# Giving the experts' last block its own code, and spreading four weight splits over three places

## The chip, the cores and the metric

The kernel runs on one core of a Trainium2 chip. A core has a matrix engine (TensorE, PE in the rows), a vector engine (VectorE, DVE), a scalar engine (ScalarE, ACT), GpSimd (POOL), and SyncE (SP), which here only issues weight transfers. Each engine works through its own list of instructions in order, and the lists are tied by semaphores. The metric is the device time of one execution in microseconds; lower is better.

## The reference, cut to what matters

Two transformer-like blocks work in float32 on 256 tokens of width 1024. The first ends with a mixture of 32 experts, each token going to four. The second has four layers; layer 0 is a gated short convolution followed by a SwiGLU network.

```python
x = first_block(...)              # mixer, attention, then moe_ffn (32 experts, top 4)
# moe_ffn, for each block of rows that belong to one expert:
g = xb @ w_gate[e] + b_gate[e];  u = xb @ w_up[e] + b_up[e]
act = minimum(g, 7) * sigmoid(1.702 * g) * (clip(u, -7, 7) + 1)
y[row_tok] += (act @ w_down[e] + b_down[e]) * row_w
# end of the first block, start of the second
x = x + gt_f * rms_norm(ff, ffn_post_g)
for i in range(4):
    hn = _rms(x, g[0])            # layer 0: conv mixer: three products of hn with conv_w_in
    x = x + _rms(m, g[1]);  x = x + _rms(swiglu(_rms(x, g[2])), g[3])
```

## The kernel before, in words

**Weights.** All weights pass through a ring of 12 slots of 1 MB each (a "piece"). SyncE waits until a slot has been read and issues the next transfer into it. One block of an expert takes 12 pieces: slots 0 to 3 for the gate, 4 to 7 for the up projection, 8 to 11 for the down projection. A block has room for 64 rows; with the experts that get more rows there are 34 blocks for these inputs, and the number is read from the table `nblk` while the kernel runs.

**The experts' loop.** TensorE does block 0 in straight code and then loops over the others. Within a turn it makes the gate and up products (`hidden`, line 847), picks the rows of the *next* block out of the tokens (`gather`, line 824), adds the result of the block before into the output (`scatter`, line 881), turns the gathered rows (`turn_gathered`, line 832) and the activations (`turn_act`, line 855), spreads the routing weights (`spread`, line 861) and makes the down product (`down`, line 871). ScalarE copies the result of `down` out of PSUM into `y_tok` (line 1436); VectorE makes the activation and the matrix `sel_t` that says where the rows go. Every turn gathers for the next one, the last turn included, where no block follows. After the loop `last_scatter` (line 889) adds the last block's result.

**The second block.** Its weights are used as two numbers of a shorter format, a high and a low part. ScalarE copies a piece to its high part (`late_first`, line 1450), VectorE subtracts it from the piece to get the low part (`late_second`, `low_part`, line 429), and TensorE then makes three products per pair of operands (lines 530 to 532). Pieces 0 to 5 of the second block go into ring slots 0 to 5 as the last expert block frees them; piece 6 and all later ones wait until TensorE has read the piece six before. `AHEAD = 4` says that the splits run four pieces ahead of the products.

**Between the two.** After its last copy to `y_tok`, ScalarE splits pieces 0 to 3, loads a function table, squares the result (`result_norm`, line 1470), and helps to form the next layer's input (`next_input`, line 1507 with `x_square`, line 1483, and `x_rstd`, lines 1488 and 1489). VectorE has the four low parts in its list ahead of `add_result`, which multiplies and adds the result (lines 1673 and 1679). TensorE turns the new x (line 950), then starts layer 0.

**Layer 0's products.** They come as 12 pairs (`late_pair`), 48 matmuls each. Pair n needs the low part of piece n, and it writes a PSUM bank that pair n-2 used: so it waits until VectorE has read pair n-2 (`stage_read`). After pair 0 TensorE spreads the factor `rstd` (`spread_rstd`, line 958), ScalarE copies it out (line 1514), and only then goes on with `late_first` of piece 4; VectorE needs the factor for its reading of pair 0. In VectorE's list the low part of piece n+4 stands ahead of the reading of pair n. Nothing but the order of the code decides what runs first on an engine.

## Time and profile before

| what | us |
|---|---|
| median of 3 runs | 2473.42 |
| lowest and highest of them | 2473.08, 2481.01 |
| the profiled execution's own time | 2478.84 |
| its span in the trace | 2477.0 |
| mean granted TensorE clock in it | 0.985 of full |

| engine | busy us | share of the span |
|---|---|---|
| TensorE, matmul | 2331.9 | 94% |
| VectorE | 1046.7 | 42% |
| ScalarE | 691.7 | 28% |

The experts' stage reads 422 GB/s from memory throughout; the second block reads less than half of that. The place of the change is the seam between the two, from about 1285 us to 1350 us of the span. In the rows below the first number is the start in us from the span's start, the second how long the merged group took; "x4" is how many instructions it holds, and the bracket tells how long the engine had been idle and what ended that. The names in front of and behind "<-" are the tiles written and read. Two instructions that follow each other on ScalarE or VectorE overlap a little, so a start minus the start before is the better price of one.

### The profile page before, as it was taken

The page shows a single profiled execution, that of the slowest core. Times are in us where ns is not written, and L with a number is a line of the kernel's source. Part 1 is how long each engine was busy: PE and PEld are TensorE (multiplying, and loading weights), DVE is VectorE, ACT ScalarE, POOL GpSimd, SP SyncE. Part 2 cuts the span into 40 slices and gives each one's busy share as a digit, 9 for nine tenths or more (in the row PEclk, how much of TensorE's full clock was granted, in tenths as well). Part 3 has the DMA queues.
Part 4 walks back from the last instruction along what each step waited for, and adds up shares of the span by engine and source line. Part 5 has one row for each costly group of instructions (what it writes and reads, how often), then busy time and mean ns, then how long its engine had stood idle before and what let it go on. Part 6 is the DMA issues. An engine that isn't in the chain of part 4 may idle for free.

```text
span 2477.0 us, 34062 instructions
## 1 busy us (share of the span) xinstructions
PE 2331.9 (94%) x13529; PEld 1582.1 (64%) x13529; DVE 1046.7 (42%) x1497; ACT 691.7 (28%) x945; POOL 4.9 (0%) x6
## 2 busy tenths in 40 slices
PE   7999899999999999999997999979999899999999
PEld 5677633333333333333335989969989789999998
DVE  7774231111111111111115765556565465576654
ACT  2121311100101001001004353454353444354443
POOL 0000000000000000000000000000000000000000
PEclk9999999999999999999998999989999999999999
DMA  8456389999999999999995555535545145544452
GB/s 358 148 210 238 147 327 422 422 422 422 422 422 421 422 422 422 422 422 422 422 422 232 184 188 183 187 134 191 186 175 190 69 163 186 185 179 163 180 185 100
DMA packets 97344, 682.20 MB, mean 275 GB/s; under 512 B 10692, under 2 KB 13528, under 8 KB 15224
## 3 DMA queue, kind: packets, MB, share of 16 engines
q1 hardware_dynamic: 94560, 673.36, 68.5%
q10 hardware_dynamic: 2712, 7.82, 0.9%
q8 instruction: 53, 0.87, 0.1%
q14 instruction: 19, 0.16, 0.0%
HBM read 680.00 MB, written 1.13 MB: 275 GB/s over the span
## 4 chain that ended last, share of the span: by engine, by line
PE 63%; DMA 30%; DVE 3%; ACT 2%; issue 1%; SPq 1%; ACTq 0%; DVEq 0%
DMA ring<-in_w_exp 28%; PE psum L530 13%; PE psum L531 13%; PE psum L532 13%; PE psum L847 8%; PE psum L598 3%; PE psum L699 2%; PE psum L871 2%; PE psum L737 1%; DMA ring<-in_w_ffn 1%; DVE arena L1679 1%; DMA ring<-in_w_ada 1%; DVE h L1673 1%; ACT ring_parts L1450 1%; PE psum L568 1%
## 5 line engine op out<-in xcount | busy, mean ns | idle before, releaser
L530 PE MATMUL psum<-x_parts,ring_parts 128*128 128x256 f32 x1920 | 546.1, 284 | 3.3 <-DVE arena_parts L1679 3.3
L429 DVE TENSOR_TENSOR ring_parts<-ring,ring_parts 128x2048 fp32r<-128x2048 f32 x181 | 414.3, 2292 | 309.9 <-ACT ring_parts L1450 305.2
L531 PE MATMUL psum<-arena_parts,ring_parts 128*128 128x256 f32 x1920 | 544.6, 284 | 0.0
L532 PE MATMUL psum<-x_parts,ring_parts 128*128 128x256 f32 x1920 | 544.5, 284 | 0.0
L847 PE MATMUL psum<-ring,arena 128*64 128x512 f32 x2176 | 487.9, 596 | 51.0 <-DMA ring<-in_w_exp 50.9
L847 PEld LDWEIGHTS psum<-ring,arena 128*64 128x64 f32 x2176 | 159.4, 136 | 338.3 <-issue 338.3
L530 PEld LDWEIGHTS psum<-x_parts,ring_parts 128*128 128x128 f32 x1920 | 369.4, 192 | 6.8 <-issue 5.4
L531 PEld LDWEIGHTS psum<-arena_parts,ring_parts 128*128 128x128 f32 x1920 | 369.4, 192 | 1.4
L1450 ACT ACTIVATE ring_parts<-ring 128x2048 fp32r<-128x2048 f32 x181 | 342.5, 1905 | 97.6 <-DMA ring<-in_w_mix 52.1
L532 PEld LDWEIGHTS psum<-x_parts,ring_parts 128*128 128x128 f32 x1920 | 369.1, 192 | 0.0
L1676 DVE TENSOR_SCALAR arena<-psum 128x512 f32<-128x512 f32 x68 | 47.1, 692 | 660.3 <-ACT arena L1428 452.0
L871 PE MATMUL psum<-ring,arena 128*64 128x512 f32 x1088 | 241.0, 595 | 0.0
L532 PE MATMUL psum<-ring_parts,arena_parts 128*128 128x512 f32 (+1 forms) x592 | 208.3, 352 | 0.0
L530 PE MATMUL psum<-ring_parts,arena_parts 128*128 128x512 f32 (+1 forms) x496 | 178.4, 360 | 0.0
L871 PEld LDWEIGHTS psum<-ring,arena 128*64 128x64 f32 x1088 | 75.1, 137 | 161.7 <-issue 160.9
L531 PE MATMUL psum<-ring_parts,arena_parts 128*128 128x512 f32 (+1 forms) x496 | 178.2, 359 | 0.0
L532 PEld LDWEIGHTS psum<-ring_parts,arena_parts 128*128 128x128 f32 x592 | 111.9, 189 | 15.3
L1397 ACT ACTIVATE arena<-psum 128x512 f32<-128x512 f32 x35 | 20.9, 598 | 351.4 <-PE psum L824 351.4
L1673 DVE TENSOR_TENSOR arena<-psum,rstd_x 128x512 f32<-128x512 f32 x112 | 77.1, 688 | 73.8 <-PE psum L532 73.8
L530 PEld LDWEIGHTS psum<-ring_parts,arena_parts 128*128 128x128 f32 x496 | 93.7, 189 | 12.7
L531 PEld LDWEIGHTS psum<-ring_parts,arena_parts 128*128 128x128 f32 x496 | 93.7, 189 | 12.2
L1436 ACT ACTIVATE arena<-psum 128x512 f32<-128x512 f32 x34 | 20.4, 599 | 237.8 <-PE psum L871 237.8
(272 smaller groups left out, 1952.8 us busy)
## 6 DMA issues: line engine op xcount, KB each, us to landing
ring<-in_w_exp SPq DMA_DIRECT2D x408, 1024.0 KB, 23.0
ring<-in_w_ffn SPq DMA_DIRECT2D x132, 1024.0 KB, 4.8
ring<-in_w_mix SPq DMA_DIRECT2D x49, 1024.0 KB, 4.8
ring<-in_w_ada SPq DMA_DIRECT2D x24, 1024.0 KB, 6.4
ring<-in_w_in SPq DMA_DIRECT2D x16, 1024.0 KB, 10.1
arena<-gain_scratch ACTq DMA_DIRECT2D x10, 512.0 KB, 3.7
ring<-in_w_out SPq DMA_DIRECT2D x4, 1024.0 KB, 4.9
ring<-in_w_attn SPq DMA_DIRECT2D x2, 1024.0 KB, 4.9
```

Of the source, the lines that this page charges most:

```text
L429: return engine.tensor_tensor(ring_parts[:, s, :], ring[:, s, :], ring_parts[:, RAW + s, :], ALU.subtract)
L530: mm(out, w[0], a[0], start=start, stop=False, **more)
L531: mm(out, w[0], a[1], start=False, stop=False, **more)
L532: return mm(out, w[1], a[0], start=False, stop=stop, **more)
L568: last = mm(psum[32 * k:32 * k + 32, bank, :], cond[:, 4 * half + k:4 * half + k + 1].broadcast_to([P, 32]), ring[:, slot, k * 512:(k + 1) ...
L598: last = mm(halves(n % 2)[:, m, :], blocks_of(slot)[:, m * KC + k, :], src[:, k, :], start=k == 0, stop=k == KC - 1)
L699: last = mm(halves(0)[:, m, :], blocks_of(slot)[:, m * KC + k, :], h[:, k, :], start=k == 0, stop=k == KC - 1)
L847: last = mm(psum[side(half), bank, :], hg[:, k, n, :], w[half][:, k * HALF:(k + 1) * HALF], start=False, stop=n == 1 and k == 3, skip_grou ...
L871: last = mm(psum[side(half), 7, :], act_t[:, f % 4, f // 4, :], w[:, (2 * k + half) * HALF:(2 * k + half + 1) * HALF], start=f == 0, stop= ...
L1450: go(ring_parts[:, RAW + s, :], ring[:, s, :], ACT.Copy).then_inc(late_high, 1)
L1673: return v.tensor_tensor(out, a, b, op)
L1676: return v.tensor_scalar(out, a, s1, s2, op0, op1)
```

## The change

The last block is taken out of the experts' loop on TensorE, ScalarE and VectorE (a second entry of `nblk` holds the loop's new end), and written again behind it without the gather, the turning of gathered rows, the selection and the two copies for a next block. ScalarE's table load moves ahead, into that last block. Of the four splits of second-block weights that stood behind the last copy to `y_tok`, one (`EARLY = 1`) now stands ahead of that copy; one stands where the first `x_square` was, ahead of forming layer 0's input, and both squares follow that; two stand behind `next_input`. The low parts on VectorE move alike.

```diff
 AHEAD = 4
+EARLY = 1
...
-            with pe.Fori(1, blocks) as b:
+            final = pe.value_load(nblk[0:1, 1:2], min_val=E - 1, max_val=E + EXTRA - 1)
+            with pe.Fori(1, final) as b:
...
+            pe.wait_ge(sem("hg_ready"), blocks)
+            pe.wait_ge(sem("picked_ready"), blocks)
+            pe.wait_ge(sem("sel_t_ready"), final)
+            pe.wait_ge(sem("act_t_ready"), final)
+            hidden(0, final)
+            hidden(1, final)
+            scatter(final)
+            turn_act(final)
+            spread(final)
+            down(final)
             pe.wait_ge(sem("sel_t_ready"), blocks)
             last_scatter(blocks)
...
             act.wait_ge(sem("tables"), 1)
             blocks = act.value_load(nblk[0:1, 0:1], min_val=E, max_val=E + EXTRA)
-            with act.Fori(0, blocks) as b:
+            def expert_gate(b):
                 act.wait_ge(pieces, b * EXPERT_PIECES + (N_PRE + GATE_DONE))
                 go(e_s, psum[:, 4, :], ACT.Sigmoid, scale=ALPHA).then_inc(sem("e_s_ready"), 1)
-                gathered_out(b + 1)
+
+            def expert_turned(b):
                 act.wait_ge(sem("act_turned"), b + 1)
                 go(act_t, psum[:, 5, :].rearrange("p (m h c) -> p m h c", h=2, c=CAP), ACT.Copy
                    ).then_inc(sem("act_t_ready"), 1)
-                turned_out(b + 1)
+
+            def expert_result(b):
                 act.wait_ge(pieces, b * EXPERT_PIECES + (N_PRE + EXPERT_PIECES))
                 act.wait_ge(sem("scatter_done"), b + 1)
                 go(y_tok, psum[:, 7, :], ACT.Copy).then_inc(sem("y_tok_ready"), 1)
+
+            final = act.value_load(nblk[0:1, 1:2], min_val=E - 1, max_val=E + EXTRA - 1)
+            with act.Fori(0, final) as b:
+                expert_gate(b)
+                gathered_out(b + 1)
+                expert_turned(b)
+                turned_out(b + 1)
+                expert_result(b)
...
-            for n in range(AHEAD):
+            expert_gate(final)
+            expert_turned(final)
+            act.preload_act_table_set("natural_log_exp_and_others")
+            for n in range(EARLY):
                 late_first(n)
+            expert_result(final)
             load_gain(1)
-            act.preload_act_table_set("natural_log_exp_and_others")
             at["result"] = at["x_norm"] = at["turned"] = 0
...
             def next_input(scales, bank, spread):
 
                 at["turned"] += 1
-                x_square(0)
+                if at["turned"] == 1:
+                    late_first(EARLY)
+                else:
+                    x_square(0)
                 for c in range(KC):
                     act.wait_ge(sem("xt_turned"), 4 * at["turned"] - 1 + c // 4)
...
                     go(h2[0][:, c, :], halves(bank, 4)[:, place_of(c), :], ACT.Copy, scale=scales[:, c:c + 1]
                        ).then_inc(sem("late_h_high"), 1)
+                if at["turned"] == 1:
+                    x_square(0)
                 x_square(1)
                 x_rstd()
                 next_gains()
...
@@ -1518,6 +1548,9 @@
                 n = LAYER_AT[layer]
                 if layer in (0, 3):
                     next_input(g2[:, 4 * layer, :], 4, 5)
+                    if layer == 0:
+                        for i in range(EARLY + 1, AHEAD):
+                            late_first(i)
                     for j in range(4):
                         for i in range(3):
                             late_first(n + 3 * j + i + AHEAD)
...
-            ts(nblk[:], end_[:, E - 1:E], float(E), None, ALU.add).then_inc(sem("tables"), 1)
+            ts(nblk[:, 0:1], end_[:, E - 1:E], float(E), None, ALU.add)
+            ts(nblk[:, 1:2], end_[:, E - 1:E], float(E - 1), None, ALU.add).then_inc(sem("tables"), 1)
...
+            final = dve.value_load(nblk[0:1, 1:2], min_val=E - 1, max_val=E + EXTRA - 1)
+            with dve.Fori(0, final) as b:
+                moe.before, moe.n = b * MOE_STEPS, 0
+                e_next = expert_of(b + 1)
+                expert_gate(b)
+                dve.wait_ge(sem("gathered"), b + 1)
+                select(b + 1, e_next)
+                expert_product(b)
+                expert_places(b)
                 pick(bass.ds(e_next, 1))
                 dve.wait_ge(sem("sel_t_ready"), b + 1)
                 assert moe.n == MOE_STEPS, moe.n
+            moe.before, moe.n = final * MOE_STEPS, 0
+            expert_gate(final)
+            expert_product(final)
+            expert_places(final)
+            assert moe.n == MOE_STEPS, moe.n
+            dve.wait_ge(sem("sel_t_ready"), blocks)
...
                 at["h"] += KC
+                if at["h"] == KC:
+                    late_second(EARLY)
                 dve.wait_ge(sem("x_rstd"), rstd_count())
                 for t in range(TT):
                     last = ts(spread_t[:, t, :], ident, rstd_t[:, t:t + 1], None, ALU.mult)
...
-            for n in range(AHEAD):
+            for n in range(EARLY):
                 late_second(n)
...
                 else:
                     c0 = 0 if layer == 0 else 1
                     next_input(g2[:, 4 * layer, :], 4)
+                    if layer == 0:
+                        for i in range(EARLY + 1, AHEAD):
+                            late_second(i)
                     w = pa("conv_w", 2, 3, KC)
                     v.memset(up[:, :, PADW - 1:PADW], 0.0)
```

ScalarE at the seam. Before, from the last turn of the loop on (line 1436 is the copy to `y_tok`, 1450 a split, 1411 the transfer of a gain row; the table load and `result_norm` follow):

```order
L1436 ACTIVATE arena<-psum 128x512 [waits scatter_done,pieces_read]
L1426 REGISTER_ALU
L1426 COMPARE_AND_BRANCH
L1447 ISA [waits late_weights_in0]
L1450 ACTIVATE ring_parts<-ring 128x2048 [waits pieces_read]
L1447 REGISTER_ALU [waits late_weights_in1]
L1450 ACTIVATE ring_parts<-ring 128x2048 [waits pieces_read]
L1447 REGISTER_ALU [waits late_weights_in2]
L1450 ACTIVATE ring_parts<-ring 128x2048 [waits pieces_read]
L1447 REGISTER_ALU [waits late_weights_in3]
L1450 ACTIVATE ring_parts<-ring 128x2048 [waits pieces_read]
L1411 DMA arena<-gain_scratch 128x1024
```

After, from the last copy of the activations to the first square of the result (1444 the activations, 1472 a split, 1450 the copy to `y_tok`, 1423 the gain row, 1495 the square):

```order
L1444 ACTIVATE arena<-psum 128x512 [waits act_turned]
L1476 ACT_TABLE_LOAD
L1469 ISA [waits late_weights_in0]
L1472 ACTIVATE ring_parts<-ring 128x2048 [waits pieces_read]
L1448 REGISTER_ALU
L1450 ACTIVATE arena<-psum 128x512 [waits scatter_done,pieces_read]
L1423 DMA arena<-gain_scratch 128x1024
L1495 ACTIVATE ada_sum,stats<-psum 128x512 [waits out_done]
```

One split and the table load stand ahead of `y_tok`, and the split waits for its piece; behind `y_tok` the squares follow at once. The second split stands behind `result_norm`, ahead of the input's eight copies.

ScalarE behind `next_input`, after the change (1544 copies the spread factor):

```order
L1544 ACTIVATE rstd_x<-psum 128x256 [waits rstd_spread]
L1469 REGISTER_ALU [waits late_weights_in2]
L1472 ACTIVATE ring_parts<-ring 128x2048 [waits pieces_read]
L1469 REGISTER_ALU [waits late_weights_in3]
L1472 ACTIVATE ring_parts<-ring 128x2048 [waits pieces_read]
L1469 REGISTER_ALU [waits late_weights_in4]
L1472 ACTIVATE ring_parts<-ring 128x2048 [waits pieces_read]
L1469 REGISTER_ALU [waits late_weights_in5]
L1472 ACTIVATE ring_parts<-ring 128x2048 [waits pieces_read]
L1472 ACTIVATE ring_parts<-ring 128x2048 [waits late_pieces_read,late_weights_in0]
```

Four splits in a row stand there, and a fifth that waits for TensorE; before it were two and the one that waits.

VectorE behind the input's low parts. Before (1679 the low part of the input, 1676 `spread_t`, 429 a weight's low part, 1673 the reading of a pair):

```order
L1679 SCALAR_TENSOR_TENSOR arena_parts<-psum,par,x_parts 128x256 [waits late_h_high] x8
L1676 TENSOR_SCALAR lnv<-con,stats 128x128 [waits x_rstd]
L1676 TENSOR_SCALAR lnv<-con,stats 128x128
L2207 MEMSET arena 128x8
L2208 MEMSET arena 128x8
L429 TENSOR_TENSOR ring_parts<-ring,ring_parts 128x2048 [waits late_weights_high,rstd_x_ready,dve_steps]
L1673 TENSOR_TENSOR arena<-psum,rstd_x 128x512 [waits late_pieces_read]
L429 TENSOR_TENSOR ring_parts<-ring,ring_parts 128x2048 [waits late_weights_high]
```

After (the same work on lines 1712, 1709, 430 and 1706):

```order
L1712 SCALAR_TENSOR_TENSOR arena_parts<-psum,par,x_parts 128x256 [waits late_h_high] x8
L430 TENSOR_TENSOR ring_parts<-ring,ring_parts 128x2048 [waits late_weights_high]
L1709 TENSOR_SCALAR lnv<-con,stats 128x128 [waits x_rstd]
L1709 TENSOR_SCALAR lnv<-con,stats 128x128
L430 TENSOR_TENSOR ring_parts<-ring,ring_parts 128x2048 [waits late_weights_high] x2
L2260 MEMSET arena 128x8
L2261 MEMSET arena 128x8
L430 TENSOR_TENSOR ring_parts<-ring,ring_parts 128x2048 [waits late_weights_high,rstd_x_ready,dve_steps]
L1706 TENSOR_TENSOR arena<-psum,rstd_x 128x512 [waits late_pieces_read]
L430 TENSOR_TENSOR ring_parts<-ring,ring_parts 128x2048 [waits late_weights_high]
```

One low part moved in ahead of `spread_t`, and two ahead of the clearing of `up`; with the one that was there already, three low parts stand ahead of the first reading of a pair.

TensorE, the second half of a block, from the last weights of `hidden` to the first of `down`. Before, in the loop, the last turn included (824 `gather`, 881 `scatter`, 832 `turn_gathered`, 855 `turn_act`, 861 `spread`, 871 `down`):

```order
L847 MATMUL psum<-ring,arena 64x512 x7
L931 REGISTER_ALU
L824 MATMUL psum<-arena 64x512 [waits sel_ready]
L824 MATMUL psum<-arena 64x512 x3
L881 MATMUL psum<-arena 128x512 [waits y_tok_ready]
L881 MATMUL psum<-arena 128x512 x3
L832 MATMUL psum<-con,arena 128x128 [waits g_tok_ready]
L832 MATMUL psum<-con,arena 128x128 x3
L855 MATMUL psum<-con,arena 128x128 [waits act_ready]
L855 MATMUL psum<-con,arena 128x128 x3
L861 MATMUL psum<-arena 128x512 [waits gate_read]
L836 REGISTER_ALU [waits act_t_ready]
L871 MATMUL psum<-ring,arena 64x512 [waits weights_in8]
```

In the last block after the change (882 `scatter`, 856 `turn_act`, 862 `spread`, 872 `down`):

```order
L848 MATMUL psum<-ring,arena 64x512 x7
L882 MATMUL psum<-arena 128x512 [waits y_tok_ready]
L882 MATMUL psum<-arena 128x512 x3
L854 REGISTER_ALU
L856 MATMUL psum<-con,arena 128x128 [waits act_ready]
L856 MATMUL psum<-con,arena 128x128 x3
L862 MATMUL psum<-arena 128x512 [waits gate_read]
L837 REGISTER_ALU [waits act_t_ready]
L872 MATMUL psum<-ring,arena 64x512 [waits weights_in8]
```

`gather` and `turn_gathered` are gone from the last block, with the waits for `sel_ready` and `g_tok_ready`.

## Rows read from the trace of the kernel before

**Rows 1.** The page: the chain that ended last, by line, share of the span.

```profile
DMA ring<-in_w_exp 28%; PE psum L530 13%; PE psum L531 13%; PE psum L532 13%; PE psum L847 8%; PE psum L598 3%; PE psum L699 2%; PE psum L871 2%; PE psum L737 1%; DMA ring<-in_w_ffn 1%; DVE arena L1679 1%; DMA ring<-in_w_ada 1%; DVE h L1673 1%; ACT ring_parts L1450 1%; PE psum L568 1%
```

**Rows 2.** Timeline of TensorE, the last expert block: start, us, what.

```profile
1301.31 3.65 PE L847 MATMUL psum<-ring,arena 128*64 128x512 f32 x16 [1.32 <-DMA ring<-in_w_exp]
1304.77 1.92 PE L824 MATMUL psum<-arena 128*64 128x512 f32 x8
1306.61 1.99 PE L881 MATMUL psum<-arena 64*128 64x512 f32 x8
1308.53 0.66 PE L832 MATMUL psum<-con,arena 128*128 128x128 f32 x4
1309.03 0.60 PE L855 MATMUL psum<-con,arena 128*128 128x128 f32 x4
...
1310.61 7.09 PE L871 MATMUL psum<-ring,arena 128*64 128x512 f32 x32
1318.48 1.99 PE L889 MATMUL psum<-arena 64*128 64x512 f32 x8 [0.79 <-ACT arena L1436]
```

**Rows 3.** Timeline of ScalarE from the last copy to y_tok.

```profile
1317.74 0.60 ACT L1436 ACTIVATE arena<-psum 128x512 f32<-128x512 f32 x1 [6.99 <-PE psum L871]
1318.24 3.70 ACT L1450 ACTIVATE ring_parts<-ring 128x2048 fp32r<-128x2048 f32 x2
...
1326.84 0.60 ACT L1470 ACTIVATE ada_sum<-psum 128x512 f32<-128x512 f32 x1
...
1328.94 0.20 ACT L1478 ACTIVATE stats<-stats 128x1 f32<-128x1 f32 x1
...
1334.97 0.84 ACT L1507 ACTIVATE x_parts<-psum,par 128x256 fp32r<-128x256 f32 x2 [2.07 <-PE psum L950]
...
1339.00 1.05 ACT L1483 ACTIVATE arena<-arena 128x1024 f32<-128x1024 f32 x1
...
1340.50 0.20 ACT L1489 ACTIVATE stats<-stats 128x2 f32<-128x2 f32 x1
...
1343.88 0.39 ACT L1514 ACTIVATE rstd_x<-psum 128x256 f32<-128x256 f32 x1 [3.17 <-PE psum L958]
1344.16 3.71 ACT L1450 ACTIVATE ring_parts<-ring 128x2048 fp32r<-128x2048 f32 x2
```

**Rows 4.** Timeline of VectorE, from the four low parts to reading pair 0.

```profile
1320.17 8.90 DVE L429 TENSOR_TENSOR ring_parts<-ring,ring_parts 128x2048 fp32r<-128x2048 f32 x4 [7.91 <-ACT ring_parts L1450]
...
1330.30 1.41 DVE L1679 SCALAR_TENSOR_TENSOR arena<-h,stats,arena 128x512 f32<-128x512 f32 x2
...
1346.20 2.29 DVE L429 TENSOR_TENSOR ring_parts<-ring,ring_parts 128x2048 fp32r<-128x2048 f32 x1 [4.94 <-ACT ring_parts L1450]
1348.41 0.68 DVE L1673 TENSOR_TENSOR arena<-psum,rstd_x 128x512 f32<-128x512 f32 x1
```

**Rows 5.** Timeline of TensorE: pair 0's first matmul, and the factor's spread behind it.

```profile
1336.11 0.55 PE L530 MATMUL psum<-x_parts,ring_parts 128*128 128x256 f32 x1 [0.38 <-DVE arena_parts L1679]
...
1343.24 0.61 PE L958 MATMUL psum<-lnv,con 128*128 128x128 f32 x4
```

**Rows 6.** Timeline of SyncE: the transfer that waits until pair 1 is read.

```profile
1349.64 0.33 SPq L493 DMA_DIRECT2D ring<-in_w_mix  x1
```

**Rows 7.** Line 493: the transfer of second-block piece 0, issue and landing.

```profile
L493 SPq DMA_DIRECT2D ring<-in_w_mix x1: 342/342/342, 1291.9 to 1291.9; - x1
DMA to landing us min/median/max: 21.7/21.7/21.7
```

**Rows 8.** Windows: busy us (x instructions) by engine, granted clock, DMA share, GB/s.

```profile
1321.00:1331.00 10.00, 0.00 (x0) 0.00 (x0) 9.96 (x8) 9.74 (x17) 0.00 (x0) 0.72 0.46 190
```

**Rows 9.** Timeline of TensorE: the same two places, layer 0's feed-forward input.

```profile
1436.83 0.55 PE L530 MATMUL psum<-x_parts,ring_parts 128*128 128x256 f32 x1 [0.38 <-DVE arena_parts L1679]
...
1443.18 0.60 PE L958 MATMUL psum<-lnv,con 128*128 128x128 f32 x4
```

**Rows 10.** Timeline of TensorE: block 0 of the experts, straight code.

```profile
318.15 7.09 PE L847 MATMUL psum<-ring,arena 128*64 128x512 f32 x32
```

12 lines of the change are left out of this document (5 added, 7 removed).

## The prediction

> **What bounds the kernel now.** I read the chain of waits by line first. The reader is to see two regimes in it: the experts' weights coming in (28% of the span), and the three products of the second block (13% each) [rows 1]. Then the timeline of TensorE at the seam. In the last expert block its last weights are still waited for (1.32 us idle, ended by a transfer) [rows 2], so until 1301.31 the transfers set the time and nothing that the change does inside the loop can be gained. From 1301.31 on there is no expert weight to wait for, and every step is one of a chain through three engines. It ends where layer 0's pairs run without a gap. A piece of work that leaves this chain is worth its full time.
>
> The windows show how the chain stands: from 1321 to 1331 TensorE does nothing, VectorE is busy 9.96 and ScalarE 9.74 of 10 us, and the granted clock falls to a mean of 0.72 [rows 8]. What fills them are four splits and four low parts (from 1318.24, and 8.90 us from 1320.17) [rows 3, 4].
>
> **The last block.** TensorE starts `gather` at 1304.77 and `scatter` at 1306.61, so `gather` takes 1.84 us; `turn_gathered` takes 1309.03 - 1308.53 = 0.50 [rows 2]. Both go: 2.34 us. `down` starts at 1310.61 - 2.34 = 1308.27, and the copy to `y_tok`, which follows the start of `down` by 1317.74 - 1310.61 = 7.13, could start at 1315.40. ScalarE has the split of piece 0 ahead of it. Piece 0 was issued at 1291.93 and landed 21.7 us later, at 1313.6 [rows 7]; a split takes 1.85 us from start to start (3.70 for two) [rows 3], so the copy starts at 1315.48. The split costs 0.08 us here, and it could cost up to what piece 0 lands later. `last_scatter` starts 0.74 us behind (1318.48 - 1317.74), at 1316.22 instead of 1318.48: 2.26 us gained.
>
> The bookkeeping ahead of the loop (one more register load on three engines, one small VectorE operation) and the changed loop ends lie beside transfers that are waited for. I cost them at nothing; with no cover they would be tenths of a us.
>
> **From the last scatter to layer 0's input.** The first square needs the first of four regions of `last_scatter`: its second pass starts some 0.2 us in and a 512-column pass ends about 0.6 later, so 1317.06. Before it was 1326.84 [rows 3]: 9.78 us. ScalarE has its factor ready 2.1 us after the first square (1328.94 - 1326.84). On VectorE the only low part left starts when the split is done (1313.6 + 1.93, the step from 1318.24 to 1320.17) and ends, after 2.29, at 1317.8, together with the first square. The second product must wait for the second square, so the first update of x starts at about 1319.6, against 1330.30 before [rows 4]. From there to the first copy of the input it was 1334.97 - 1330.30 = 4.67 us, which is all dependence. I call that copy S: 1324.27 instead of 1334.97, 10.7 us earlier. The second split runs meanwhile on ScalarE, from about 1321.4 to 1323.3: hidden, with 1 us to spare.
>
> **From the input to the factor.** Pair 0 starts 1.14 us after S (1336.11 - 1334.97) [rows 3, 5]. Now two things can hold the spread of the factor. By TensorE: pair 0 took 7.13 us with the clock low at its start [rows 5] and 6.35 at the same place of the feed-forward [rows 9], so S + 7.5 to S + 8.3. By the factor: it was ready at 1340.50 + 0.2 = S + 5.7; the square moved behind the copies adds 1.17 (the 1.05 of line 1483 and its read-out), S + 6.9. VectorE's low part 1 starts when the input is done, at S + 4.65, and ends at S + 6.9 too; the diagonal takes 0.5: ready at S + 7.5. I take S + 7.6, 1331.87, against 1343.24: 11.4 us earlier. This is where the gain is largest.
>
> **What is late next.** Splits 2 and 3 and their low parts now stand behind the factor. ScalarE begins them 0.92 us after the spread (1344.16 - 1343.24). VectorE begins its low part 2.04 after that (1346.20 - 1344.16), and makes three in a row, at 2.22 each (8.90 / 4), before it reads pair 0; before it was one. ScalarE makes a split in 1.85, so VectorE is the slower. The reading takes 0.68, and clearing `up` and the signals 0.2. Sum: 0.92 + 2.04 + 3 x 2.22 + 0.68 + 0.2 = 10.5 us after the spread, at 1342.35. Pair 2 needs the bank that this reading frees. Pair 1 will have ended long before. From the spread of before to the transfer that waits for pair 1 are 1349.64 - 1343.24 = 6.4 us [rows 5, 6]: about 0.35 of spread, 5.85 of pair (48 matmuls of 0.122) and 0.2 of signal. So it ends at 1331.87 + 6.2 = 1338.1. So TensorE, which had no gap there, waits 4.3 us. Queued behind it is everything: TensorE works in order. Before, pair 2 began at 1343.24 + 6.2 = 1349.45. It begins at 1342.35 now: **7.1 us earlier**, not 11.4.
>
> From pair 2 on I see nothing more that is late. Low part 5 and the reading of pair 1 end 2.9 us after pair 2 begins, low part 6 2.2 us later, both within its 5.85 us. The reading of pair 2 follows pair 2 as before, and from there the second block goes as it did, only earlier.
>
> **Sum.** 2.26 + 7.52 (9.78 - 2.26) + 0.92 (to S) + 0.67 (to the factor) - 4.3 (the new wait) = 7.1 us. The profiled execution took 2478.84, so its like would take 2471.7. The median of the runs is 5.4 us below it; the same difference taken from 2473.42 gives 2466.3, and I say 2466.5. The unknowns at either end: if TensorE's clock stays at its full level over the seam, S is 0.5 us earlier and the gain 7.7; if pair 0 takes its 7.13 us again, the spread is at S + 8.3 and the gain 6.4.
>
> TensorE's idle in the seam was over 10 us [rows 8], with the clock fallen before its end. The gap shrinks, but a wait of 4.3 us appears between pairs 1 and 2. The Trainium skill (TensorE: Matmul & The Clock Gate, HAM oscillation) has it that a wait between groups of matmuls lets the clock fall, so that the next group starts slow: a rule against this change, and the first rival below.
>
> **The rivals.**
>
> *The clock falls in the new wait.* It fell before, in the pause that began at 1320.5 (1318.48 + 1.99) [rows 2, 8], and pair 0 then took 7.13 us, the feed-forward's first 6.35, where a pair at the full level takes 5.85 [rows 5, 9]: 0.5 to 1.3 us. So pair 2 would pay 0.5 to 1.3 us, gain 6.2, 2467.3. Against it: the wait is less than half of the old pause, and dense pairs stand on both sides of it. If it held in full at the top of its price, the gain would be 5.8 us, still not a loss.
>
> *The wait for pair 0's bank does not bind.* If VectorE were quicker through the three low parts, or the order did not matter, the 11.4 us at the spread would be kept: 2462.0. For it: the splits' pieces have all landed. Against it: three times 2.22 in a strict order cannot be less than 6.66.
>
> *Slower: the new straight code stalls.* TensorE leaves its loop near 1288 instead of 1318, with the transfer queue full: weight transfers issued there took 21.7 us to land [rows 7]. If the fetch of the code behind the loop had to stand in that queue, the last block would begin about 1309 instead of 1288. Its gate and up products take 2 x 7.5, so the second half would start near 1324 instead of 1304.77: 19 us late, less the 7.1: 12 us slower, 2485. It decides from a stall of some 9 us (1.3 us are covered by the wait for weights). Against it: block 0 is straight code too and ran its 32 matmuls in 7.09 us, as inside the loop [rows 10, 2], and `last_scatter` behind the old loop's end began 0.14 us after the copy to `y_tok` ended. The Trainium skill (Runtime: NRT & Kernel Launch, Instruction fetch mechanics) says that code is fetched ahead page by page over a queue of its own, and that only a taken branch out of the window stalls; by that rule leaving a loop by falling through costs nothing.
>
> **How the numbers follow.** The forecast (gain 6.4 to 7.7) gets 0.66, the clock rival 0.18, the kept gain 0.09, the slow rival 0.07. The measurement of this kernel can tell about 0.3%, 7.4 us, from no change; the forecast lies just inside it. The runs of before spread over 8 us with the median near the lowest, so a later median is more likely high. Of the forecast's cases I give 0.42 to more than 7.4 us, of the clock rival's 0.2, of the kept gain all: 0.28 + 0.04 + 0.09 = 0.41 faster. Slower 0.07, the same 0.52. The range reaches to the kept gain below, 2461.5, and above to a gain of nearly nothing by a high median, 2473.5.
>
> **What would show it.** Right: no idle over 0.3 us on TensorE between `hidden` and `last_scatter` but for the copy; `down` starting 3.3 us after the second weights of `hidden` end; the first square about 1317; TensorE idle 4 to 4.5 us between pairs 1 and 2, ended by VectorE's reading of pair 0; the same distance from pair 2 to the end. Wrong: an idle before the last block's first matmul (the slow rival), `y_tok` waiting on the split for over 0.5 us (piece 0 later than 1314), or matmuls of pair 2 at twice 0.12 us (the clock).

## The result, and the profile after it

The changed kernel took 2474.07 us, median of 20 executions (2470.75 to 2478.05). The kernel before, executed as often beside it, took 2479.12 (2473.08 to 2484.98). The ratio is 0.9982, with a 95% interval of 0.9975 to 0.9988: faster by 4.5 us (3.0 to 6.2); the two medians differ by 5.05. The forecast was 7.1 us faster, 2466.5, from a range of 2461.5 to 2473.5; the time lies 0.6 us above that range. Two things put it there, and they are kept apart below. The gain was smaller by 2.6 us. And the median from which it was taken off, 2473.42 of three executions, was 5.7 us below that of the twenty. Either alone would have left the time inside the range.

The page of the changed kernel, its span, its first part and its chain:

```profile
span 2474.0 us, 34026 instructions
PE 2331.7 (94%) x13517; PEld 1583.1 (64%) x13517; DVE 1047.1 (42%) x1493; ACT 690.4 (28%) x943; POOL 4.9 (0%) x6
PE 63%; DMA 29%; DVE 4%; ACT 2%; issue 1%; SPq 1%; ACTq 0%; DVEq 0%
```

Busy times and chain are those of before [rows 1] within 1%: a change of two thousandths can't be read from them. It is read from the timeline of the seam. TensorE in the changed kernel (start, length, engine, line, tiles, count, and in brackets the idle time ahead with what ended it):

```profile
1302.06 3.65 PE L848 MATMUL psum<-ring,arena 128*64 128x512 f32 x16 [1.32 <-DMA ring<-in_w_exp]
1305.64 1.99 PE L882 MATMUL psum<-arena 64*128 64x512 f32 x8
1307.56 0.65 PE L856 MATMUL psum<-con,arena 128*128 128x128 f32 x4
1309.20 7.09 PE L872 MATMUL psum<-ring,arena 128*64 128x512 f32 x32
1317.14 1.99 PE L890 MATMUL psum<-arena 64*128 64x512 f32 x8 [0.85 <-ACT arena L1450]
1326.51 0.55 PE L531 MATMUL psum<-x_parts,ring_parts 128*128 128x256 f32 x1 [0.32 <-DVE arena_parts L1712]
1333.45 0.60 PE L970 MATMUL psum<-lnv,con 128*128 128x128 f32 x4
...
1343.83 0.58 PE L531 MATMUL psum<-x_parts,ring_parts 128*128 128x256 f32 x1 [4.02 <-DVE arena L1706]
...
1349.12 0.41 PE L531 MATMUL psum<-x_parts,ring_parts 128*128 128x256 f32 x1
1349.33 0.37 PE L532 MATMUL psum<-arena_parts,ring_parts 128*128 128x256 f32 x1
...
1350.01 0.28 PE L531 MATMUL psum<-x_parts,ring_parts 128*128 128x256 f32 x1
1350.13 0.28 PE L532 MATMUL psum<-arena_parts,ring_parts 128*128 128x256 f32 x1
```

The first row is the last wait for expert weights; it answers to the row at 1301.31 of before [rows 2]. `gather` and the small turn are gone: the scatter (L882) is followed by `turn_act` (L856) directly. `down` (L872) starts 7.14 us after the weights, where it was 9.30 in before. L970 spreads the factor. The row at 1343.83 is the first matmul of pair 2: it waited 4.02 us for VectorE, and the last four rows show that its matmuls were still 0.21 apart at 1349.12, and 0.12 from about 1349.6.

The other two engines at the seam, ScalarE and VectorE of the changed kernel:

```profile
1314.60 1.91 ACT L1472 ACTIVATE ring_parts<-ring 128x2048 fp32r<-128x2048 f32 x1 [4.45 <-PE psum L872]
1316.41 0.58 ACT L1450 ACTIVATE arena<-psum 128x512 f32<-128x512 f32 x1
1318.27 0.60 ACT L1495 ACTIVATE ada_sum<-psum 128x512 f32<-128x512 f32 x1 [1.27 <-PE psum L890]
1322.66 1.90 ACT L1472 ACTIVATE ring_parts<-ring 128x2048 fp32r<-128x2048 f32 x1
1325.37 0.84 ACT L1535 ACTIVATE x_parts<-psum,par 128x256 fp32r<-128x256 f32 x2 [0.82 <-PE psum L962]
1334.37 9.10 ACT L1472 ACTIVATE ring_parts<-ring 128x2048 fp32r<-128x2048 f32 x5
...
1336.31 4.49 DVE L430 TENSOR_TENSOR ring_parts<-ring,ring_parts 128x2048 fp32r<-128x2048 f32 x2 [3.51 <-ACT ring_parts L1472]
1340.88 2.29 DVE L430 TENSOR_TENSOR ring_parts<-ring,ring_parts 128x2048 fp32r<-128x2048 f32 x1
1343.09 0.68 DVE L1706 TENSOR_TENSOR arena<-psum,rstd_x 128x512 f32<-128x512 f32 x1
...
1352.36 0.69 DVE L1706 TENSOR_TENSOR arena<-psum,rstd_x 128x512 f32<-128x512 f32 x1 [3.59 <-PE psum L533]
```

L1472 is a split, L1450 the copy to `y_tok`, L1495 the first square, L1535 the input's copies, L430 a low part, L1706 the reading of a pair's bank. Three low parts stand ahead of the reading of pair 0 at 1343.09, and that reading is what the pair 2 of the rows above waited for. The last row is the reading of pair 2. The count x5 of L1472 is splits 2 to 6 in a row.

The windows around the new wait (length, busy time and count by engine, then the granted clock):

```profile
1340.00:1342.00 2.00, 0.00 (x0) 0.00 (x0) 1.97 (x4) 2.00 (x2) 0.00 (x0) 1.00 0.63 115
1342.00:1343.00 1.00, 0.00 (x0) 0.00 (x0) 1.00 (x1) 1.00 (x1) 0.00 (x0) 0.84 0.99 410
1344.00:1345.00 1.00, 1.00 (x5) 1.00 (x6) 1.00 (x1) 0.00 (x0) 0.00 (x0) 0.50 0.05 16
1346.00:1348.00 2.00, 2.00 (x11) 2.00 (x11) 2.00 (x2) 0.00 (x0) 0.00 (x0) 0.50 0.03 8
1350.00:1351.00 1.00, 1.00 (x11) 1.00 (x10) 0.00 (x0) 0.00 (x0) 0.00 (x0) 1.00 0.00 0
```

While TensorE stood idle, from 1339.81 to 1343.83, the granted clock fell to half, 1.2 GHz (the mean from 1342 to 1343 is 0.84), and it stayed there until about 1349.4, 5.6 us into a pair without a gap.

**Where the time went.** What lies ahead of the seam and behind it differs from one execution to the next by a few us, so I measure the seam from its own first row, the last weights, over the spread of the factor (L970) to VectorE's reading of pair 2. In before these are 1301.31, 1343.24 [rows 2, 5] and 1355.41; in the changed kernel 1302.06, 1333.45 and 1352.36. The start of pair 2 and its reading in before, on lines 530 and 1673:

```profile
1349.45 0.28 PE L530 MATMUL psum<-x_parts,ring_parts 128*128 128x256 f32 x1
1355.41 0.69 DVE L1673 TENSOR_TENSOR arena<-psum,rstd_x 128x512 f32<-128x512 f32 x1 [1.31 <-PE psum L532]
```

The three distances side by side, in us:

| | weights to spread | spread to reading | sum |
|---|---|---|---|
| before | 41.93 | 12.17 | 54.10 |
| changed | 31.39 | 18.91 | 50.30 |
| difference | -10.54 | +6.74 | -3.80 |

So 10.5 us are gained up to the factor, and 6.7 of them given back in the two pairs behind it: 4.0 as the wait, and 2.6 as slow matmuls (the remaining 0.15 lies between the two). From the reading of pair 2 to the last turns of the program are 1116.52 us, before 1116.50.

### The profile page after: what moved, and what is told of

Its sections match the earlier page's. It is cut to its first block, busy times and chain, and to the rows that moved or that the text cites. A ratio compares the mean times of both kernels' runs of the same rounds, so it can differ in the third digit from the quotient of the medians.

```text
span 2474.0 us, 34026 instructions
## 1 busy us (share of the span) xinstructions
PE 2331.7 (94%) x13517; PEld 1583.1 (64%) x13517; DVE 1047.1 (42%) x1493; ACT 690.4 (28%) x943; POOL 4.9 (0%) x6
## 3 DMA queue, kind: packets, MB, share of 16 engines
HBM read 680.00 MB, written 1.13 MB: 275 GB/s over the span
## 4 chain that ended last, share of the span: by engine, by line
PE 63%; DMA 29%; DVE 4%; ACT 2%; issue 1%; SPq 1%; ACTq 0%; DVEq 0%
DMA ring<-in_w_exp 28%; PE psum L531 13%; PE psum L532 13%; PE psum L533 13%; PE psum L848 8%; PE psum L599 3%; PE psum L700 2%; PE psum L872 2%; PE psum L738 1%; DVE arena L1712 1%; DMA ring<-in_w_ffn 1%; DVE arena L1706 1%; DVE h L1706 1%; ACT ring_parts L1472 1%; PE psum L569 1%
## 5 line engine op out<-in xcount | busy, mean ns | idle before, releaser
L430 DVE TENSOR_TENSOR ring_parts<-ring,ring_parts 128x2048 fp32r<-128x2048 f32 x181 | 414.4, 2291 | 311.8 <-ACT ring_parts L1472 306.8
L1472 ACT ACTIVATE ring_parts<-ring 128x2048 fp32r<-128x2048 f32 x181 | 342.4, 1905 | 104.2 <-DMA ring<-in_w_mix 54.5
L872 PE MATMUL psum<-ring,arena 128*64 128x512 f32 x1088 | 241.0, 595 | 0.0
L872 PEld LDWEIGHTS psum<-ring,arena 128*64 128x64 f32 x1088 | 75.1, 137 | 161.7 <-issue 160.9
L1706 DVE TENSOR_TENSOR arena<-psum,rstd_x 128x512 f32<-128x512 f32 x112 | 77.0, 688 | 75.6 <-PE psum L533 75.6
## 6 DMA issues: line engine op xcount, KB each, us to landing
ring<-in_w_in SPq DMA_DIRECT2D x16, 1024.0 KB, 10.5
```

What stands on the lines that cost most here:

```text
L430: return engine.tensor_tensor(ring_parts[:, s, :], ring[:, s, :], ring_parts[:, RAW + s, :], ALU.subtract)
L872: last = mm(psum[side(half), 7, :], act_t[:, f % 4, f // 4, :], w[:, (2 * k + half) * HALF:(2 * k + half + 1) * HALF], start=f == 0, stop= ...
L1472: go(ring_parts[:, RAW + s, :], ring[:, s, :], ACT.Copy).then_inc(late_high, 1)
L1706: return v.tensor_tensor(out, a, b, op)
```

## The experiments

Theory A, formed from these rows: the gain is the profile's 3.80 us, and the clock, fallen in the new wait, makes pair 2 slow. Its rivals are that the loop's part alone or the splits' part alone is the gain, that the slow matmuls are not the wait's doing, and that something in the straight code costs time. All kernels below were timed against the kernel before. The numbers of the seam come from one profile of each, in the same three places as above.

**The loop's part alone.** All four splits stand where they stood before, and the last block is taken out of the loop:

```
-EARLY = 1
+EARLY = 4
-            act.preload_act_table_set("natural_log_exp_and_others")
+            expert_result(final)
             for n in range(EARLY):
                 late_first(n)
-            expert_result(final)
+            act.preload_act_table_set("natural_log_exp_and_others")
 (and the first input's square ahead of its copies again)
```

> The changed kernel's loops (last block without gather) with the splits and the table load where they were before: four behind the last copy to y_tok. Theory A (the change's gain is the loop's 2.3 us plus what the splits give, cut by a wait of 4.0 us and by a pair 2 at half clock, 2.5 us): the seam moves by 2.3 us as a whole, 2.3 us faster than before (ratio 0.9991), no wait between pairs 1 and 2, pair 2 in 5.85 us. Theory B (the code ahead of and behind the loop costs up to 0.75 us, the offset that the two profiles show at 1302 us): 1.5 us faster (0.9994), with hidden's last weights again later than 1301.3.

Measured: 2477.8 us, ratio 0.9997 (0.9988 to 1.0006). TensorE's spread and VectorE's reading of pair 2 in its profile:

```profile
1304.38 3.65 PE L848 MATMUL psum<-ring,arena 128*64 128x512 f32 x16 [1.31 <-DMA ring<-in_w_exp]
1343.43 0.60 PE L970 MATMUL psum<-lnv,con 128*128 128x128 f32 x4
1355.59 0.69 DVE L1701 TENSOR_TENSOR arena<-psum,rstd_x 128x512 f32<-128x512 f32 x1 [1.31 <-PE psum L533]
```

The spread is 39.05 us behind the weights, 2.88 nearer than in before, and the reading 12.16 behind it, as in before. Of the 2.88, 2.10 stand already at the start of pair 0 (32.70 us behind the weights, 34.80 in before), near the 2.34 of the removed work. The other 0.78 is pair 0 itself, 6.35 us long here and 7.13 in before, and its length changes from one profile to the next without any change of code (see the table below). There is no new wait. The timed gain of 0.7 us is smaller than the profile's, though 2.9 us (0.9988) is still at the end of its interval; the time can't tell theory A from theory B or from no gain.

Theory B, that straight code costs time, is answered for the last block by its own rows. From its first gate matmul (1288.24 in before, 1288.97 in the changed kernel, 1291.29 here) to the last weights are 13.07, 13.09 and 13.09 us. The last weights are late at 1304.38 because the first expert block already began late, at 320.94 and not at 318.15. Of the ten profiles with the straight block, eight have 13.1 to 13.25 us here. In two, with the first split behind the copy and with 30 matmuls again, it was 14.4 and 14.6, with a wait for the last weights of 2.66 and 2.85 us instead of 1.3. What held the weights there stays open, and so does a small cost of the code ahead of the loop: the first expert block's start varies by more than that without any change of code (see below).

**The splits' part, nearly alone.** The old loop with its gather, and three of the four splits in their new places (`EARLY = 1`, and the lines of the change that move `late_first`, `late_second` and the square). The first split stands directly behind the copy to `y_tok`, not ahead of it as in the change, and the table load behind that:

> The loops as before the change, the splits as after it, but the first one directly behind the last copy to y_tok instead of ahead of it, and the table load behind that. Theory A: first square at about 1321.3, the factor's spread about 6.7 us earlier than before (1336.5), then a wait of 4.0 us and a slow pair 2 (8.4 us instead of 5.85): together 0.2 us faster, a ratio of 1.000. Rival C (the slow pair 2 is chance or belongs to the loop change): 2.7 us faster, 0.9989. Rival D (no cost at all behind the spread): 6.7 us faster, 0.9973.

Measured: 2480.27 us, ratio 1.0011 (1.0002 to 1.002). TensorE in its profile, and VectorE's reading of pair 2:

```profile
1301.17 3.65 PE L848 MATMUL psum<-ring,arena 128*64 128x512 f32 x16 [1.32 <-DMA ring<-in_w_exp]
...
1336.62 0.60 PE L959 MATMUL psum<-lnv,con 128*128 128x128 f32 x4
1346.99 0.58 PE L531 MATMUL psum<-x_parts,ring_parts 128*128 128x256 f32 x1 [4.01 <-DVE arena L1682]
1355.60 0.69 DVE L1682 TENSOR_TENSOR arena<-psum,rstd_x 128x512 f32<-128x512 f32 x1 [3.67 <-PE psum L533]
```

The factor is spread 35.45 us behind the weights, 6.5 us earlier than in before. It is of no use: the same wait, 4.01 us, and the same slow pair (reading 18.98 behind the spread) give back 6.8. So the new wait and the slow pair belong to the moved splits and not to the loop, and in these places the splits are worth nothing. This is not the whole of the change's second part: what the first split gains ahead of the copy is measured further below.

**Keep the clock through the wait.** Thirty matmuls fill TensorE between pairs 1 and 2:

```
+                        if layer == 0 and n == 1:
+                            again = two_blocks(at["late"] - 1)
+                            for q in range(30):
+                                k, m = q // 6 % KC, q // 3 % 2
+                                mm(halves(2)[:, m, :], again[0][:, m * KC + k, :], h2[0][:, k, :], ...)
```

> The changed kernel with 30 extra matmuls (operands of pair 1 again, into PSUM bank 2, result unused) between pairs 1 and 2, some 3.6 us in the wait of 4.0. Theory A: the granted clock stays at 1.00, pair 2 starts at the same distance (10.4 us) behind the factor's spread and takes 5.85 instead of 8.4 us: 2.5 us faster than the changed kernel, 7.0 faster than before (0.9972). Rival C (pair 2 is slow for another reason, such as VectorE or ScalarE working beside it): pair 2 stays at 8.4 us, 4.5 us faster than before (0.9982).

Measured: 2474.2 us, ratio 0.9983 (0.9974 to 0.9993). The first matmul of pair 2 in its timeline, VectorE's reading of the pair, and two windows of it:

```profile
1343.92 0.39 PE L531 MATMUL psum<-x_parts,ring_parts 128*128 128x256 f32 x1 [0.41 <-DVE arena L1712]
1349.98 0.69 DVE L1712 TENSOR_TENSOR arena<-psum,rstd_x 128x512 f32<-128x512 f32 x1 [1.12 <-PE psum L533]
```

```profile
1344.00:1345.00 1.00, 1.00 (x9) 1.00 (x10) 1.00 (x1) 0.00 (x0) 0.00 (x0) 1.00 0.16 57
1346.00:1348.00 2.00, 2.00 (x19) 2.00 (x19) 2.00 (x3) 0.00 (x0) 0.00 (x0) 1.00 0.00 0
```

Pair 2 starts as far behind the spread as in the changed kernel (10.37 us), now at the full clock, and its reading is 6.06 us behind its start (1349.98 - 1343.92) where the changed kernel took 8.53 (1352.36 - 1343.83). So the fallen clock costs 2.5 us here, in the profile, and work beside the pair is not what makes it slow. The timed ratio did not show it: the expected 0.9972 lies outside its interval.

**A shorter pause.** The same with fifteen matmuls, so that a pause is left:

> The changed kernel with 15 extra matmuls (result unused) directly behind pair 1, so that the wait ahead of pair 2 is some 2.2 us of idle instead of 4.0. Theory A (pair 2 is slow because TensorE stood still): with the shorter pause the granted clock stays up, pair 2 takes 5.9 us; from the last expert weights to the reading of pair 2 some 48.0 us as with 30 extra matmuls, against 50.3 in the changed kernel; 2.3 us faster than it (ratio to before 0.9973). Rival C (work beside it): 50.3 us, 0.9982.

Measured: 2473.1 us, ratio 0.9972 (0.9960 to 0.9984). The first matmul of pair 2, its reading, and the windows of the pause and of the pair behind it:

```profile
1342.18 0.39 PE L531 MATMUL psum<-x_parts,ring_parts 128*128 128x256 f32 x1 [2.22 <-DVE arena L1712]
1348.24 0.69 DVE L1712 TENSOR_TENSOR arena<-psum,rstd_x 128x512 f32<-128x512 f32 x1 [1.12 <-PE psum L533]
```

```profile
1340.00:1342.00 2.00, 0.00 (x0) 0.00 (x0) 2.00 (x2) 1.83 (x2) 0.00 (x0) 1.00 0.99 406
1344.00:1346.00 2.00, 2.00 (x19) 2.00 (x18) 2.00 (x3) 0.00 (x0) 0.00 (x0) 1.00 0.00 0
```

After an idle time of 2.22 us the clock was at its full level, and the reading of pair 2 was again 6.06 us behind the pair's start. Between pairs 1 and 2 only the pause of 4.02 us cost more than its own length.

**The three together, once more.** The 30 matmuls hadn't shown in the time and the 15 had, so the changed kernel itself and both variants ran again beside each other on one chip:

> The changed kernel itself, unaltered, timed beside the two kernels whose extra matmuls keep the clock, on one chip. Open is whether the slow matmuls of pair 2 cost time or are only a profile's. Theory A (they cost 2.5 us): ratio to the kernel before 0.9982 as before, some 4.5 us, and the two others lower than this one. Theory N (the timed executions do not pay them): all three ratios alike.

> The changed kernel with 30 more matmuls between pairs 1 and 2, whose results are not used (the bank is written again by pair 2). In its first profile the clock stayed at full and the seam was 2.25 us shorter than the changed kernel's, but its ratio was 0.9983. Theory A: 2.25 us less than the changed kernel beside it, a ratio of some 0.9973 if that one has 0.9982. Theory N: the same ratio as the changed kernel, within 0.0004.

> The changed kernel with 15 more matmuls between pairs 1 and 2, results unused, so that the pause is 2.2 us and not 4.0. Theory A: 2.5 us less than the changed kernel beside it, ratio some 0.9972. Theory N: the same ratio as the changed kernel, within 0.0004.

Measured, 12 executions of each: 2477.11 us, ratio 0.9988 (0.9977 to 1.0) for the changed kernel; 2474.62, 0.9988 (0.9978 to 0.9998) with 30; 2473.62, 0.9974 (0.9965 to 0.9983) with 15. The first row is of the changed kernel, the second with 30, the third with 15 matmuls:

```profile
1347.05 0.58 PE L531 MATMUL psum<-x_parts,ring_parts 128*128 128x256 f32 x1 [4.02 <-DVE arena L1706]
```

```profile
1343.61 0.39 PE L531 MATMUL psum<-x_parts,ring_parts 128*128 128x256 f32 x1 [0.43 <-DVE arena L1712]
```

```profile
1346.21 0.39 PE L531 MATMUL psum<-x_parts,ring_parts 128*128 128x256 f32 x1 [2.22 <-DVE arena L1712]
```

All three profiles repeat within 0.3 us what the first ones had: from pair 2's start to its reading 8.24, 6.06 and 6.05 us. The medians are 2.5 and 3.5 us below that of the changed kernel; theory A expected 2.25 and 2.5. The ratios, which are not the quotients of these medians, say so for the 15 matmuls (1.4 thousandths, though the two intervals overlap), but for the 30 they are equal, as theory N has it. So the price of the clock is shown in every profile, and in the time it is supported by one variant and left open by the other.

**Read pair 0 first.** The wait itself goes if VectorE does less ahead of the reading. Only low part 2 stays ahead of the loop over the pairs; none is made ahead of the reading of pair 0 and one each ahead of those of pairs 1 to 3, so that the parts trail the old order by two, and this is caught up with two parts each ahead of the readings of pairs 4 and 5:

```
                     if layer == 0:
-                        for i in range(EARLY + 1, AHEAD):
-                            late_second(i)
+                        late_second(EARLY + 1)
+                    def lows(layer, pair):
+                        first = {0: (), 1: (3,), 2: (4,), 3: (5,), 4: (6, 7), 5: (8, 9)}
+                        return first.get(pair, (pair + AHEAD,)) if layer == 0 else (pair + AHEAD,)
...
-                            late_second(n + 3 * j + i + AHEAD)
+                            for p in lows(layer, 3 * j + i):
+                                late_second(n + p)
```

> The changed kernel with VectorE's low parts 3 and 4 moved behind the reading of pairs 0 and 1 (one low part instead of three ahead of the first reading), and the two that are then owed (6 and 8 a place later each) made up before the readings of pairs 4 and 5. Theory A: pair 2 follows pair 1 without a wait and at the full level: 4.0 + 2.5 = 6.5 us faster than the changed kernel, 11 us faster than before (0.9956). Rival E (VectorE has no slack for what is owed, so the wait only comes back at pair 4 or 5): a wait of 2 to 4 us there, some 5 to 8 us faster than before (0.997 to 0.998).

Measured: 2467.32 us, ratio 0.9954 (0.9940 to 0.9967), the fastest of all. TensorE's spread and VectorE's readings of pairs 0 and 2:

```profile
1299.98 3.65 PE L848 MATMUL psum<-ring,arena 128*64 128x512 f32 x16 [1.33 <-DMA ring<-in_w_exp]
1331.44 0.60 PE L970 MATMUL psum<-lnv,con 128*128 128x128 f32 x4
...
1334.31 2.29 DVE L430 TENSOR_TENSOR ring_parts<-ring,ring_parts 128x2048 fp32r<-128x2048 f32 x1 [3.65 <-ACT ring_parts L1472]
1336.67 0.69 DVE L1706 TENSOR_TENSOR arena<-psum,rstd_x 128x512 f32<-128x512 f32 x1
1343.60 0.69 DVE L1706 TENSOR_TENSOR arena<-psum,rstd_x 128x512 f32<-128x512 f32 x1 [1.24 <-PE psum L533]
```

Pair 0 is read 5.2 us behind the spread (1336.67 - 1331.44), before TensorE has ended pair 1, and it is read behind one low part instead of three. TensorE has no wait in the pairs, not at pairs 4 and 5 either, where the owed parts are made, so rival E is out. The reading of pair 2 is 12.16 us behind the spread, as in before. The seam is 10.48 us shorter than before's, the time 11.4 (8.2 to 14.9, from five executions). This is the experiment that settles the cause: all that the changed kernel gave back, it gave back to the order of three low parts. The split into 4.0 of wait and 2.5 of clock rests on the profiles; the interval of the time would also hold the wait alone.

**The first split behind the copy.** The same kernel, with `expert_result(final)` ahead of the first split:

> The version that reads pair 0 first, with the first split moved from ahead of the copy to y_tok to directly behind it. Theory A (ahead of the copy it costs 0.08 us, since piece 0 lands just in time and ScalarE idles): the first square comes 1.2 to 1.8 us later (the copy 0.1 earlier, the split 1.85 in front of the square, of which the wait for the first region hides 0.5 to 1), so 45 us from the last expert weights to the reading of pair 2 instead of 43.6, 1.4 us slower than that version, ratio to before 0.9960. Rival F (the split ahead of the copy only shifts the wait): 43.6 us, 0.9954.

Measured: 2471.18 us, ratio 0.9968 (0.9956 to 0.9980), 1.4 thousandths above that with the split ahead. The two intervals overlap, so it is the profile that tells them apart. Its seam is 1.94 us longer, all of it ahead of the spread (33.40 against 31.46), and its TensorE row ahead of the layer's input shows why:

```profile
1321.59 1.97 PE L962 MATMUL psum<-con,arena 128*128 128x128 f32 x8 [4.10 <-DVE arena L1712]
```

With the split ahead that wait was 2.44 us. The low part of this split starts later, and the updates of x, queued behind it on VectorE, start 18.98 us behind the weights (1319.46 - 1300.48) instead of 16.92. The copy to `y_tok` gains nothing by it: it starts 14.28 behind the weights, against 14.27. So the split ahead of `y_tok` is free, and behind it costs 1.7 us at this row; the other 0.3 is pair 0, which took 7.36 us at the low clock instead of 7.08.

With this the change adds up. At the start of pair 0, counted from the last weights, the loop's part gives 2.10 us (34.80 to 32.70), the three other splits 6.43 (34.80 to 28.37), and the first split ahead of the copy 1.66 (26.04 to 24.38): 10.19, where the changed kernel has 10.35 (34.80 to 24.45). These are the starts of pair 0 at 1336.11 in before, 1337.08 with the loop alone, 1329.54 with the splits, 1324.36 with read first, 1326.52 in this kernel and 1326.51 in the changed one, each less its own last weights. The wait and the slow pair take 6.7 to 6.8 of it. By these numbers, as an estimate, a good half of the remaining 3.80 us is the loop's, and the rest is the first split's.

**Keep the clock over the whole seam.** Seven further matmuls, five behind the last scatter and two between the turns, on top of read first:

> The version that reads pair 0 first, with 5 extra matmuls behind the last scatter and 2 between the turns of the two token halves (results unused), so that TensorE has no pause over 1 us in the seam. Theory A (pair 0 took 6.9 to 7.1 us instead of 5.85 because TensorE had stood still): pair 0 in 5.9 us; the factor's spread is then held by VectorE's diagonal, 7.5 us behind the first copy of the input, instead of by pair 0 at 8.2: 1.0 us faster than without, 42.6 us to the reading of pair 2, ratio to before 0.9950. Rival G (the pair is slow because its input comes at 0.54 us per chunk): pair 0 stays near 7 us and nothing is gained.

Measured: 2468.93 us, ratio 0.9950 (0.9937 to 0.9963). TensorE:

```profile
1331.23 0.36 PE L531 MATMUL psum<-x_parts,ring_parts 128*128 128x256 f32 x1 [0.51 <-DVE arena_parts L1724]
1337.57 0.71 PE L982 MATMUL psum<-lnv,con 128*128 128x128 f32 x4 [0.35 <-DVE lnv L1721]
```

The granted clock was 1.00 from the last scatter to the spread. Pair 0 took 6.34 us to the spread, with 0.35 of it a wait for the factor's diagonal, where it took 7.08 without the seven matmuls. So the low clock made pair 0 slow, and not the pace of its input (rival G). The seam is 42.62, 1.0 us shorter than without them; the time can't tell the two apart.

| kernel | weights to spread | spread to reading | sum | ratio |
|---|---|---|---|---|
| before | 41.93 | 12.17 | 54.10 | 1 |
| loop alone | 39.05 | 12.16 | 51.21 | 0.9997 |
| splits, the first behind the copy | 35.45 | 18.98 | 54.43 | 1.0011 |
| changed | 31.39 | 18.91 | 50.30 | 0.9982 |
| changed, again | 30.72 | 18.64 | 49.36 | 0.9988 |
| 30 matmuls in the wait | 31.62 | 16.43 | 48.05 | 0.9983 |
| 30 matmuls, again | 30.73 | 16.54 | 47.27 | 0.9988 |
| 15 matmuls in the wait | 30.72 | 16.43 | 47.15 | 0.9972 |
| 15 matmuls, again | 31.57 | 16.43 | 48.00 | 0.9974 |
| read first | 31.46 | 12.16 | 43.62 | 0.9954 |
| split behind the copy | 33.40 | 12.16 | 45.56 | 0.9968 |
| clock kept in the seam | 30.34 | 12.28 | 42.62 | 0.9950 |

The second column takes three values by mechanism: 12.2 with no wait, 16.4 to 16.5 with a wait (idle, or filled by the extra matmuls), 18.6 to 19.0 with the wait and the fallen clock. The first column differs by up to 0.9 us between two profiles of one kernel. That is pair 0: its length was 6.94 and 6.43 us in the changed kernel, 7.09 and 6.34 with 30 matmuls, 6.52 and 7.19 with 15. Differences below 0.9 us in that column are not read as effects of the code.

## Why the prediction was right in direction and wrong in size

- **The last block: right.** `gather` and its turn went, and `down` started 2.16 us nearer to the weights (7.14 against 9.30; 2.34 was forecast). No stall of the straight code took their place: the block's first half took 13.09 us against 13.07, and the slow rival (12 us) did not occur.
- **The split ahead of `y_tok`: right.** The copy started 7.21 us behind `down` (1316.41 - 1309.20), 0.08 more than in before, which is the 0.08 forecast. In the other profiles the wait ahead of the last scatter was 0.79 to 0.94 us, so the cost there lies between nothing and 0.15.
- **The way to the factor: 0.8 us too early.** `last_scatter` started 15.08 behind the weights, forecast 14.91. The first square came another 1.13 behind it, forecast 0.84. S, the first copy of the input, was at 23.31, forecast 22.96, so 0.35 of the 0.8 was lost ahead of it. Pair 0 took 6.94 us from its start to the spread (1333.45 - 1326.51); the forecast had S + 7.6 for the spread and it was S + 8.08, between the two ends given (7.5 and 8.3). The other 0.48 is the clock at pair 0, whose first 11 matmuls ran at half.
- **The new wait: right.** From the spread to pair 2 are 10.38 us (1343.83 - 1333.45), forecast 10.5; the wait was 4.02, forecast 4.3, ended by VectorE's reading of pair 0, as named. The sum of the counts by 2.22 us held.
- **"From pair 2 on I see nothing more that is late": this step failed.** The forecast let pair 2 run at the full clock. The clock rival had the mechanism, and was given 0.18 and a price of 0.5 to 1.3 us. Measured were 2.57: pair 2 was read 8.53 us behind its start and not 5.96. The price was read from two other places, where half level lasted 1 to 3 us into the pair. Here it lasted 5.6 us, 26 matmuls of 0.213 instead of 0.12, which is 26 x 0.09 = 2.4 us. I argued that a wait less than half the old pause, between dense pairs, would hardly let the clock fall; 4.02 us did, and 2.22 us did not. The Trainium skill (TensorE: Matmul & The Clock Gate, HAM oscillation) describes groups of matmuls that each start at half rate because of the wait ahead of them. The trace agrees: pair 2, behind its 4.02 us, began at a granted clock of 0.50.
- **The sum.** 7.1 - 0.73 (the way to pair 2's start) - 2.57 (the slow pair) = 3.80, the seam's measured difference. The time says 4.5 (3.0 to 6.2).
- **The median of before: this term was off too, by 5.7 us.** I took three executions' median as the level. It was 2473.42, and twenty have 2479.12. I had written that the median was near the lowest and a later one more likely high, but I let this shift only the chances, not the time. The upper end, 2473.5, was meant as "a gain of nearly nothing by a high median", and it is the low median with no gain at all: a high median had no room in it. A gain of 7.1 taken from 2479.1 is 2472.0, and one of 4.5 taken from 2473.4 is 2468.9, both inside the range; together they are outside.

What stays open: why the variant with 30 matmuls doesn't show its 2.25 us in the ratios. Other stretches vary by as much or more. In the twelve profiles the first expert block starts between 315.2 and 321.3 us (316.3 and 321.3 in the two profiles of the kernel with 15 matmuls). The way from there to the last weights is between 983.0 and 986.2 us, and from the reading of pair 2 to the last turns between 1114.6 and 1120.0, in no order of the kernels. The same holds for the loop's part alone, 0.7 us in time and 2.9 in the seam. Part of the variation goes with TensorE's clock: the changed kernel's executions with a mean granted clock of 0.987 or 0.986 took 2472.4 us on average (5 executions), those with 0.982 or 0.983 took 2477.2 (3). Which of the two is the cause isn't shown.

## What to carry to other kernels

When work is moved behind a dependence that it delayed, follow it on every engine that it lands on: here the splits left the path of the factor and their low parts took the place ahead of the reading that frees a bank, so in the kernel with only the splits moved 6.5 us gained became 0.3 lost. Putting the reading ahead of two of the low parts gave it back. A wait put between dense matmuls costs its length and, if the clock falls in it, the slow matmuls behind it; let the range of these reach to the whole of the next group at half clock, and not only to the slow stretches seen elsewhere (here 26 of its 48 matmuls were slow). And with three runs that spread over 8 us, let the range hold the spread of the level as well as that of the gain.

## What was not expected of the hardware

- Between pairs 1 and 2 the granted clock fell within a pause of 4.02 us (in all three profiles with it, 8.53, 8.24 and 8.61 us from pair 2's start to its reading) and stood at full through pauses of 2.22 us (two of two). This is no border between short and long pauses: ahead of pair 0 of the changed kernel no pause was over 2.44 us, with groups of short turns between them, and the clock fell all the same (a mean of 0.71 from 1322.0 to 1322.5, 0.50 behind it).
- The time at half level after a pause isn't one number. At pair 0 of the changed kernel it was about 2.4 us of dense matmuls (1326.51 to 1328.9), where turns had run ahead from 1321.57; at pair 2 it was about 5.6 us (1343.83 to 1349.4), and about 5 when the same kernel ran again.
- The last block as straight code with the transfer queue full ran as it did inside the loop in eight of ten profiles: 13.1 to 13.25 us from its first gate matmul to the last weights, 13.07 in before, and 7.09 for `down` in both. The other two had 14.4 and 14.6. Every one of the ten shows a single transfer of instructions, 0.02 MB, between 1290 and 1310 us, and neither of the two with the old loop does. In the two it lay in the 3 us ahead of the last weights, but so it did in the first profile with 15 matmuls, which had no longer wait, so whether it has to do with the two stays open.
